# A two-layer block kernel: the modulation products leave the attention of the first layer, and whole and single-row products take turns in its first seven merges

**Profile.** How to read it: one execution, slowest core, us unless ns; L and a number is a source line. 1 busy time by engine, 2 the same in 40 slices (tenths; PEclk the granted TensorE clock), 3 DMA queues, 4 the chain that set the end, 5 groups by cost and what they waited for, 6 DMA issues and landing times. The chain is left out here.

```text
span 3727.3 us, 34545 instructions
## 1 busy us (share of the span) xinstructions
PE 3066.5 (82%) x9132; PEld 1638.4 (44%) x9132; DVE 2116.5 (57%) x4976; ACT 989.1 (27%) x2897; POOL 1064.5 (29%) x820
## 2 busy tenths in 40 slices
PE   7789988777777777777778997777777889987998
PEld 5454444232332332232245863223222657764676
DVE  5888824677677767677647126766665422213323
ACT  1240012333333333333323113333332310023101
POOL 0000001555555555555510004555555000000000
PEclk9999999999999999999989999999999999997999
DMA  6125624999999999999941329999999324441343
GB/s 252 68 91 214 234 78 165 421 422 422 421 422 422 422 421 422 422 418 422 422 188 46 115 118 406 422 422 421 422 422 422 139 107 153 151 158 40 136 153 113
DMA packets 133022, 1037.41 MB, mean 278 GB/s; under 512 B 14768, under 2 KB 14896, under 8 KB 16304
## 3 DMA queue, kind: packets, MB, share of 16 engines
q0 software_dynamic: 110592, 805.36, 52.0%
q1 hardware_dynamic: 22320, 230.70, 16.4%
HBM read 1034.95 MB, written 1.05 MB: 278 GB/s over the span
## 5 line engine op out<-in xcount | busy, mean ns | idle before, releaser
L981 PE MATMUL wide<-arena 128*128 128x512 f32 x2304 | 1074.2, 610 | 347.0 <-ACT arena L1331 347.0
L1502 POOL DMA_INDIRECT arena<-in_uv_tab,arena x576 | 782.6, 1359 | 640.5 <-PE wide L981 545.6
L1983 DVE CUSTOM_DVE_ANT_0 arena<-arena,xn 128x1024 f32<-128x1024 f32 x576 | 704.2, 1224 | 383.8 <-DMA arena<-in_uv_tab,arena 370.9
L981 PEld LDWEIGHTS wide<-arena 128*128 128x128 f32 x2304 | 418.3, 191 | 974.3 <-ACT arena L1331 553.3
L981 PE MATMUL wide<-hT_b,arena 128*128 128x512 f32 x768 | 360.7, 613 | 122.3 <-ACT arena L1331 122.3
L1322 ACT ACTIVATE arena<-arena 128x2 f32<-128x2 f32 x384 | 78.7, 205 | 1225.9 <-DVE arena L1983 1225.9
L1064 PE MATMUL ring<-hT_b,wbuf 128*128 128x256 f32 x1536 | 338.8, 379 | 2.7 <-ACT hT_b L1343 2.7
L1502 POOL DMA_INDIRECT hT_b<-in_uv_tab,arena x192 | 258.8, 1348 | 232.4 <-PE wide L981 184.2
L1983 DVE CUSTOM_DVE_ANT_0 hT_b<-hT_b,xn 128x1024 f32<-128x1024 f32 x192 | 235.0, 1224 | 148.8 <-DMA hT_b<-in_uv_tab,arena 148.8
L1064 PEld LDWEIGHTS ring<-hT_b,wbuf 128*128 128x128 f32 x1536 | 291.7, 190 | 60.7 <-issue 23.3
L1492 POOL COPY arena<-arena 128x16 uint32 (+1 forms) x48 | 23.0, 480 | 945.9 <-DVE arena L1944 945.6
(11 more groups left out here) (268 smaller groups left out, 3007.5 us busy)
## 6 DMA issues: line engine op xcount, KB each, us to landing
wbuf<-in_w_ffn SPq DMA_DIRECT2D x48, 1536.0 KB, 6.3
wbuf<-in_w_mod_rows SPq DMA_DIRECT2D x44, 1024.0 KB, 5.1
wbuf<-in_w_m SPq DMA_DIRECT2D x16, 2048.0 KB, 8.3
arena<-in_uv_tab,arena POOLq DMA_INDIRECT x576, 12.5
wbuf<-in_w_out SPq DMA_DIRECT2D x4, 2048.0 KB, 7.6
wbuf<-in_w_query SPq DMA_DIRECT2D x4, 2048.0 KB, 7.5
wbuf<-in_lru_in SPq DMA_DIRECT2D x4, 2048.0 KB, 12.2
wbuf<-in_w_a SPq DMA_DIRECT2D x4, 1344.0 KB, 11.9
```

Source lines behind the costliest of these rows:

```text
L981: last = mm(wbank(g)[:, h * 512:(h + 1) * 512], dg[:, k % SLOTS, :], uv[k % SLOTS][:, D + h * 512:D + (h + 1) * 512], start=False, stop=False,
L1502: nc.gpsimd.indirect_dma_start(uv[k % SLOTS], None, w["uv_tab"], bass.IndirectOffsetOnAxis(ap=ixf[:, par, k:k + 1], axis=0))\
L1983: V.tensor_tensor_reduce(u, u, xn[:, t, :], 1.0, 0.0, ALU.mult, ALU.add, dots[:, par, k:k + 1]).then_inc(dot_done, 1)
```

**Starting point.**

| | us |
|---|---|
| time, median of 3 runs | 3731.99 (3730.74 to 3737.33) |
| the profiled execution | 3729.12, span 3727.3 |
| TensorE busy (82% of the span) | 3066.5 |
| VectorE busy (57%) | 2116.5 |
| products on VectorE (L1581): 176, mean of one | 1.221 |
| first and last rescale of a probability tile in the attention of layer 0 (L1807) | 181.97 and 264.31 |
| first VectorE operation of merge 0, 1 and 2 | 278.05, 305.52, 332.99 |

**Computes.**

```python
def adaln(cond, w_mod, b_mod):
    return jnp.split(jax.nn.silu(cond) @ w_mod + b_mod, 6, axis=-1)

def mixer_sublayer(x, ctx, mod_x, mod_c, lp, rope, update_ctx):
    sh, sc, gt = mod_x
    csh, csc, cgt = mod_c
    hx = modulate(rmsnorm(x, lp['g_norm1']), sh, sc)
    hc = modulate(rmsnorm(ctx, lp['g_norm1']), csh, csc)
    ...
    a_x = latent_attention(q_x, jnp.concatenate([k_c, k_x], axis=1), jnp.concatenate([v_c, v_x], axis=1))
    x = x + gt[:, None, :] * branch_merge(a_x, zf_x, zc_x, zg_x, lp)
    if update_ctx:
        ...
        ctx = ctx + cgt[:, None, :] * branch_merge(a_c, zf_c, zc_c, zg_c, lp)
    return x, ctx

def branch_merge(a_o, zf, zc, zg, lp):
    b, t, _ = zg.shape
    g = jax.nn.sigmoid(zg.astype(jnp.float32)).astype(zg.dtype).reshape(b, t, N_BRANCH, D_MODEL)
    m = (g[:, :, 0] * (a_o @ lp['wb_attn'])
         + g[:, :, 1] * (fourier_mix(zf) @ lp['wb_fnet'])
         + g[:, :, 2] * (conformer_conv(zc, lp) @ lp['wb_conv']))
    return m @ lp['w_out']

for i in range(DEPTH):            # DEPTH = 2, D_MODEL = 1024, 256 tokens, 256 context rows
    sh1, sc1, gt1, sh2, sc2, gt2 = adaln(c, w_mod[i], b_mod[i])
    csh1, csc1, cgt1, csh2, csc2, cgt2 = adaln(c_ctx[None, :], w_mod[i], b_mod[i])
    update_ctx = i < DEPTH - 1
    x, ctx = mixer_sublayer(...)
    x = x + gt2 * peer_ffn(modulate(rmsnorm(x, g_norm2[i]), sh2, sc2), ...)
    if update_ctx:
        ctx = ctx + cgt2 * peer_ffn(modulate(rmsnorm(ctx, g_norm2[i]), csh2, csc2), ...)
```

**Modification.** The attention carries no products. Of layer 1, the blocks 16 to 47 are computed for `c` alone, as nothing reads them for `c_ctx`: their 16 items have two products instead of four. The 20 whole items (80 products) and these 16 (32 products) are dealt out to the first seven merges, a whole one and a single-row one in turns, five items in most merges, with 16, 16, 16, 18, 16, 16 and 14 products, a third behind each branch. The places 4 and 5 alternate within a merge, beginning at 4. The scales of layer 1's second normalization are computed for one row.

```diff
--- before.py
+++ after.py
@@ -10,6 +10,8 @@
 
 
 from contextlib import ExitStack
+
+import itertools
 
 import numpy as np
 
@@ -184,14 +186,17 @@
                 s.mod_pe.append((item("w_mod", 0, i, 4096, "third", i), ring.take(), i))
                 s.mod_pe[i][0].release = ("ring", s.mod_pe[i][1])
                 s.mod_a += mod_items([(0, 4 + 2 * i), (0, 5 + 2 * i)], (4, 5))
-            rest = [(0, i) for i in range(8, 24)] + [(1, i) for i in range(24)]
+            whole = [(0, i) for i in range(12, 24)] + [(1, i) for i in range(8)]
+            alone = [(1, i) for i in range(8, 24)]
+            for j in range(DC - 1):
+                a, b = whole[(20 * j + 6) // 7:(20 * j + 26) // 7], alone[16 * j // 7:16 * (j + 1) // 7]
+                rest.append([it for pair in itertools.zip_longest(a, b) for it in pair if it])
         s.norm1 = ring.take(DC)
         s.zc = item("w_zc", l, 0, 8 * 512, "third", 0)
         s.conv_in = ring.take(4)
         s.zc.release = ("ring", s.conv_in + 3)
         s.wa = [item("w_a", l, i, 4 * 672, "middle", i) for i in range(2)]
-        s.mod_early = mod_items(rest[0:4], (5,))
-        rest = rest[4:]
+        s.mod_early = mod_items([(0, i) for i in range(8, 12)] if l == 0 else [], (5,))
         s.kvq = wide.take(4)
         for it in s.wa:
             it.release = ("wide", s.kvq + 3)
@@ -208,13 +213,10 @@
         s.cv_t = ring.take(s.n)
         s.cv_b = ring.take(2)
 
-        s.mod_b = mod_items(rest[0:2], (4, 5))
-
         def merge_item(j):
             return item("w_m", l, j, 4096, "third", j % 2)
 
         s.merge = [merge_item(0), merge_item(1)]
-        s.mod_b += mod_items(rest[2:8], (4, 5))
 
         N = HEADS * s.n
         s.N = N
@@ -233,7 +235,7 @@
             g = ring.take(2 * BRANCH)
             s.merge[j].release = ("ring", g + 2 * BRANCH - 1)
             s.merge[j] = s.merge[j], g
-            s.mods.append(mod_items(rest[8 + 4 * j:12 + 4 * j], (4, 5)))
+            s.mods.append(mod_items(rest[j] if j < len(rest) else [], (4, 5)))
             if j + 2 < DC:
                 s.merge.append(merge_item(j + 2))
         s.grow1 = grow(s.sets)
@@ -1591,13 +1593,37 @@
                         junk_written[st] = did(V.tensor_tensor(mods, mods, bc(bias, 2, [P, 2, 2]), ALU.add))
 
 
+            def merge_products(lot, b):
+
+                units = [(it, m, st) for it in lot for m in range(2)
+                         for st in range(1 if it.l == 1 and it.i >= DC else 2)]
+                for it, m, st in units[len(units) * b // BRANCH:len(units) * (b + 1) // BRANCH]:
+                    one = it.l == 1 and it.i >= DC
+                    k = m if one else st
+                    if m == 0 and st == 0:
+                        here(dve, it)
+                    need(junk_written[k])
+                    ins = V.tensor_tensor_reduce(junk[k], W(it)[:, m * D:(m + 1) * D], grow[:, st, :], 1.0, 0.0,
+                                                 ALU.mult, ALU.add, mod[:, it.l, 2 * it.i + m, st:st + 1])
+                    if m == 0 or (st == 0 and not one):
+                        junk_written[k] = did(ins)
+                        continue
+                    ins.then_inc(mod_read, 1)
+                    dve.wait_ge(mod_read, it.count)
+                    need(junk_written[0])
+                    sets = 1 if one else 2
+                    bias = C("b_mod", it.l * 6 * DC + 2 * it.i, 2)
+                    mods = mod[:, it.l, 2 * it.i:2 * it.i + 2, 0:sets]
+                    junk_written[k] = did(V.tensor_tensor(mods, mods, bc(bias, 2, [P, 2, sets]), ALU.add))
+
             def scales(l, which):
 
                 gname = ("g_norm1", "g_norm2")[which]
                 sc = 3 * which + 1
+                n = 1 if (l, which) == (1, 1) else 2
                 return did(V.scalar_tensor_tensor(
-                    amod[:, l, which, :, :], mod[:, l, sc * DC:(sc + 1) * DC, :], 1.0,
-                    bc(C(gname, l * DC, DC), 2, [P, DC, 2]), ALU.add, ALU.mult))
+                    amod[:, l, which, :, 0:n], mod[:, l, sc * DC:(sc + 1) * DC, 0:n], 1.0,
+                    bc(C(gname, l * DC, DC), 2, [P, DC, n]), ALU.add, ALU.mult))
 
             def norm(g0, tiles, l, which):
 
@@ -1806,7 +1832,6 @@
                         need(v)
                         V.tensor_scalar(prob[:, j % 3, 0:kk], prob[:, j % 3, 0:kk], rinv[:, j % 4:j % 4 + 1],
                                         None, ALU.mult).then_inc(p_ready, 1)
-                        mod_products(s.mod_b, j, j + 1)
 
                 vs = {}
                 for j in range(DC):
@@ -1829,7 +1854,7 @@
                                 dve.wait_ge(m_ready, DC * l + j + 1)
                             else:
                                 vs[0, j] = did(ins)
-                        mod_products(s.mods[j], (0, 5, 10)[b], (5, 10, 16)[b])
+                        merge_products(s.mods[j], b)
                 if l == 0:
                     need(junk_written[1])
                     v = scales(0, 1)
```

**After the run.** New time over old: 0.9967, so close to no change.

The kernel after the change takes 3719.17 us (median of 7 runs, 3717.40 to 3725.46), beside 3733.10 us before in the same comparison. The ratio is 0.9967, with a 95% interval of 0.9957 to 0.9977: faster by 0.33%, and by 13.9 us between the two medians. The profiled execution took 3717.4 us, span 3715.6. That is 11.7 us less than the profiled one before: the first merge begins 14.3 us earlier, and the part behind the merges, which the change hardly touches, took 2.6 us more in this execution, within the 8 us that repeated executions spread over.

A forecast was written before the change was run, and what follows sets the result against it. The prediction took VectorE to bound layer 0's attention before the change and TensorE after, with TensorE pacing the merges. From 3732 us it took 14 saved in the attention and added 1 lost: about 3719 us, range 3711 to 3729.

The forecast's parts named there:

- 37 us of work removed, about 14 gained: Layer 0 attention: removing 32 products takes 37 us off VectorE, but TensorE then sets the pace, so 13 to 14 us saved.
- The sizes in the attention: Layer 0 attention: a head falls from 10.6 to 8.9 us, the 32 steps from 82 to about 69 us.
- TensorE paces it after: Layer 0 attention without products: TensorE's work sets the pace, 2.51 us per 512-key step and 1.5 us per 256-key step.
- The merges absorb the loading: Eight merges: VectorE's load waits, 31 us a merge if it always lags, are nearly all absorbed, with 0 to 3 us lost.
- The ring holds about 15 us: Merges: the four-bank ring lets VectorE lag TensorE by roughly 15 us.
- the strongest way to fail: Merges: loads land in 7 or 8 us, VectorE's lag passes the ring's room; about 3735 us, or 3745.

**Why the prediction was right.**

The forecast was 3719 us, faster by about 14, and the kernel took 3719.2 us where it had taken 3733.1. The path and the direction were right. The size is partly luck, as several terms were off and made up for each other.

**The main cause.** In 32 steps of the first layer's attention a product of the modulation, 1.15 us long, stood on VectorE between one tile's rescale and the next tile's maximum. TensorE's transposes wait for that rescale: 1.05 us in one step of a head before, 0.20 us after. A head (four steps) went from 11.06 to 9.22 us and the attention up to the merges from 96.1 to 81.9 us. These 14.1 us are the whole gain, as the eight merges, the column blocks of `branch_merge` that took over the products, needed 209.44 us before and 209.43 after. With the products went the loads of their weights, 95 GB/s in a head before and none after. No run separates the two, but the other operations of a step are as long with the loads as without them: the maximum 0.69 us, the rescale 0.49, the transposes 0.65 and 0.66.

**37 us of work removed, about 14 gained: held.** The prediction said that VectorE set the pace (10.74 busy of 11.06 us a head) and that TensorE would after (9.03 of 9.22). The Trainium skill says in "Perfetto Trace Analysis", section "Optimization Strategies", that when TensorE is idle waiting for others, the engines that block the critical path are the ones to optimize; the trace agrees, TensorE's gap of 1.05 us at the rescale shrank to 0.20. The price of a product was read from the trace, 1.22 us long and 1.15 from start to start. The page "VectorE: DVE Perf Modes" of the Trainium skill, in the section on the TRN2 errata, gives (N + 151) / 0.96 GHz for an fp32 `tensor_tensor` add, an estimate of 1.224 us for 1024 elements; the trace's mean of 1.22 us for this two-input product agrees.

**The sizes in the attention: off in both directions.** The prediction took a head at 10.6 us before, the mean over the 32 steps, and at 8.9 after, a sum of TensorE's work in a head of the middle. In the middle a head measured 11.06 and 9.22 us: TensorE's own work is 9.03, and 0.19 us in which it still waits had been left out. The last two heads are shorter, 9.75 and 8.90 us before and 7.90 and 6.43 after, so the mean over the same steps fell to 8.7, and the 32 steps took 67.4 us where 69 were forecast. Of the 14.9 us gained there, 0.8 were lost again before the merges: TensorE, which now sets the pace, began the last transposes 1.33 us behind the last rescale, where it had been 0.59. The sum had no term for that. What is left is 14.1, beside a forecast of 13 to 14.

**"TensorE paces it after": true, with a condition the prediction did not name.** VectorE's work still costs time where it stands in the way. Two extra products a head behind the steps 2 and 3 made a head 9.81 us and the kernel 3725.7 us, with VectorE busy 8.47 of 9.82. The same two behind the steps 1 and 2 left a head at 9.22 us and the kernel at 3718.4. Behind step 3 VectorE had been idle for 0.46 us only: the product of 1.15 us held the next maximum up by 0.60 us, and TensorE's wait for the rescale behind it grew from 0.20 to 0.79 us. Behind step 1 it had been idle for 0.83 us: the maximum came 0.23 us later, and TensorE did not wait. Behind step 2 the idle time was 1.38 us, and the product fitted. So two of the four products a head can stand in the attention at no cost to a head of the middle; in the last head they cost 1.0 us.

**The merges absorb the loading: the outcome held, the size of the waits did not.** The prediction expected waits for loads of about 4.5 us at each merge's start and 1.5 us twice within, 31 us a merge if VectorE always lags (its terms add up to 30.2), and yet only 0 to 3 us lost. The one does not follow from the other: seven merges at 31 us against TensorE's 27.5 make a lag of 25 us, and the ring, the four banks between the two engines, was taken to hold 15. The waits came out shorter: 34.3 us in 18, of 2.6 to 4.3 us at the starts of six merges and mostly 0.8 to 1.0 us within. VectorE's merges began 28.6 us apart on average, it fell up to 8.3 us behind, and it caught up in the eighth merge, which has no products. None of it was lost. With the two places for the loads alternating across merges the waits fell to 12.7 us and the time stayed at 3720.4 us.

**The ring holds about 15 us: held.** The prediction read this from no row; a run gave it. With all 144 products kept whole in the merges, TensorE stalled first when VectorE was 17.9 us behind, and waited 2.9 us: 14.9 us had been free. That kernel took 3739.6 us, slower than before. So the outcome forecast as the strongest way to fail, a lag beyond what the ring holds, exists. It came at 31.7 us of VectorE a merge, little more than the 31 that the prediction named.

**What each half of the change is worth.** Single-row products alone, with the attention left as it was, gave 3732.8 us against 3732.0 before: nothing, though VectorE had 37 us less to do in the merges, which take 209.43 us with either load. Moving the products alone gave 3739.6: a loss of 7.6 us. Together they gave 13.9 us gained. The single-row half makes the room in the merges that the other half uses; it is worth about 20 us there and none by itself.

**What to carry to other kernels.**

Side work on an engine costs by the place in which it stands: look at the idle time in front of each of the engine's operations within one period, and put the side work where that gap is at least as long as it, or so nearly that nothing on the path waits for what comes late. Here 1.15 us of work cost nothing in gaps of 1.38 and 0.83 us, and 0.6 us in a gap of 0.46. A stage with a ring of buffers takes side work up to its partner's pace, and for a while beyond it by as much as the ring holds, if a stretch without such work follows in which to catch up. Work left out where it is not on the path is worth nothing until something that is on the path is moved into the room.

**What the runs showed of the hardware that was not expected.**

A stall of TensorE cost more than its own length here. With all products whole in the merges, 2.94 us of waiting at 398.6 was followed by 4.4 us at a granted clock of 0.50 (1.2 GHz instead of 2.4), then 3 us at 0.73. Over the merges the clock was 0.97, and TensorE's busy time was 7.0 us longer (216.27 us where it was 209.32), beside 10.8 us of waits. The Trainium skill's page "TensorE: Matmul & The Clock Gate", in the section "What's actually happening", has 1.2 GHz as the level of an idle engine, which is the level that the trace shows here. In the kernels before and after the change TensorE has no such wait in the merges, and the clock stays at 1.00 there.
